# A causal mask in a decoder block: added to the scores by a second matmul instead of multiplied into the exponentials

**Trace summary.** One profiled execution on the slowest core, in us unless ns is written; L12 is line 12 of the kernel. 1 busy time (PEld: TensorE's weight loads), 2 busy tenths in 40 slices (PEclk: granted clock), 3 DMA queues, 4 the chain that ended last, 5 costly groups with the idle time before them and its releaser, 6 DMA issues.

```text
span 3252.8 us, 49057 instructions; the slowest of 8 cores (3225.5 to 3252.8 us)
## 1 busy us (share of the span) xinstructions
PE 3041.0 (93%) x16529; PEld 1508.9 (46%) x16844; DVE 1572.7 (48%) x2631; ACT 1063.2 (33%) x1904; POOL 741.8 (23%) x660
## 2 busy tenths in 40 slices
PE   5889899999989999999999989999999998999898
PEld 2445555555554444444444434444444443444343
DVE  7677655555553115666665132166666530001554
ACT  4676666666664222122222011122222210112111
POOL 4412211111111330122222111122222221110333
PEclk8999999999999999999999999999999998999999
DMA  8322111110333788454444667755655566666762
GB/s 213 90 52 47 29 30 26 22 34 7 70 110 94 196 198 195 86 91 89 82 89 83 148 164 188 153 99 87 90 87 85 89 113 143 136 132 145 200 166 100
DMA packets 86370, 346.25 MB, mean 106 GB/s; under 512 B 9104, under 2 KB 17552, under 8 KB 70128
## 3 DMA queue, kind: packets, MB, share of 16 engines
q0 software_dynamic: 28768, 177.68, 32.6%
q1 hardware_dynamic: 57360, 165.42, 16.3%
HBM read 455.72 MB, written 64.49 MB: 160 GB/s over the span
## 4 chain that ended last, share of the span: by engine, by line
PE 77%; DVE 7%; DMA 7%; issue 4%; ACT 3%; SPq 1%; POOL 1%; DVEq 0%; ACTq 0%; another core or an unknown queue 0%; POOLq 0%
PE psall L786 30%; PE psall L828 13%; PE psall L734 7%; PE psall L600 6%; PE psall L848 6%; DMA arena<-hbuf 3%; PE psall L684 3%; PE psall L666 3%; PE psall L766 3%; PE psall L620 2%; DMA arena<-w_down 2%; DMA arena<-xT 1%; DVE arena L1089 1%; PE psall L866 1%; ACT arena L915 1%
## 5 line engine op out<-in xcount | busy, mean ns | idle before, releaser
L786 PE MATMUL psall<-arena 128*128 128x512 bf16 x4500 | 989.6, 380 | 11.7 <-DVE arena L1244 6.2
L786 PEld LDWEIGHTS psall<-arena 128*128 128x128 bf16 x4592 | 449.9, 98 | 551.2 <-issue 11.6
L828 PE MATMUL psall<-arena 128*128 128x512 bf16 x2760 | 614.2, 382 | 35.0 <-DMA arena<-w_down 32.1
L600 PE MATMUL psall<-arena 128*128 128x512 bf16 x1534 | 460.9, 384 | 12.1 <-DVE arena L1089 8.5
L828 PEld LDWEIGHTS psall<-arena 128*128 128x128 bf16 x2816 | 276.8, 98 | 372.0 <-issue 46.2
L937 ACT ACTIVATE arena<-psall 128x512 bf16<-128x512 f32 (+3 forms) x640 | 316.0, 533 | 183.1 <-PE psall L666 142.9
L982 ACT ACTIVATE arena<-psall 128x512 f32<-128x512 f32 x246 | 146.7, 597 | 673.0 <-PE psall L786 669.4
L1333 DVE TENSOR_TENSOR arena<-psall,arena 128x512 f32<-128x512 f32 x64 | 41.2, 686 | 541.6 <-PE psall L828 440.5
L684 PE MATMUL psall<-arena 128*128 128x129 bf16 x2176 | 226.1, 221 | 25.6 <-DVE arena L1156 22.8
L1393 POOL TENSOR_TENSOR arena<-arena 128x512 bf16<-128x512 f32 x100 | 118.3, 1183 | 554.1 <-DVE arena L1096 386.5
L848 PE MATMUL psall<-arena 128*128 128x512 bf16 x1004 | 227.3, 382 | 13.6 <-DVE arena L1349 12.5
(11 more groups left out here) (162 smaller groups left out, 3194.9 us busy)
## 6 DMA issues: line engine op xcount, KB each, us to landing
arena<-hbuf SPq DMA_DIRECT2D x96, 512.0 KB, 7.0
arena<-w_gate POOLq DMA_DIRECT2D x44, 1024.0 KB, 9.6
arena<-w_up POOLq DMA_DIRECT2D x44, 1024.0 KB, 9.7
arena<-w_down POOLq DMA_DIRECT2D x64, 704.0 KB, 8.1
hbuf<-arena SPq DMA_DIRECT2D x64, 512.0 KB, 5.4
arena<-w_in POOLq DMA_DIRECT2D x17, 1024.0 KB, 8.3
arena<-xT SPq DMA_DIRECT2D x16, 1024.0 KB, 9.3
arena<-xT SPq DMA_DIRECT2D x32, 512.0 KB, 7.0
```

The lines of the kernel that those rows point to most:

```text
L600: mm = pe.matmul(ps[b], lhsT=wB[wi % 3][:, k, c0:c0 + 128], rhs=uT[:, k, tc * 512:tc * 512 + 512], start=k == 0, stop=k == 15)
L786: mm = pe.matmul(ps[bank], lhsT=weights[:, k0 + k, c0:c0 + 128], rhs=u[:, k, :], start=first and k == 0, stop=done and k == 7, skip_group_ ...
L828: mm = pe.matmul(ps[bb[t]], lhsT=wd[q % 3][:, f % 22, :], rhs=aT[:, f, t * 512:t * 512 + 512], start=f == 0, stop=f == NF - 1)
```

**Old kernel.**

| what | value |
|---|---|
| time, median of 3 runs | 3252.74 us (3252.45 to 3771.62) |
| profiled execution: time; span of its slowest core | 3254.61 us; 3252.8 us |
| spans of the eight cores | 3225.5 to 3252.8 us |
| busy over the span | PE 93%, DVE 48%, ACT 33%, POOL 23% |
| heads with two maps, 371 to 1010 us: busy | PE 580.88, ACT 415.75, DVE 368.83, POOL 100.07 us of 639 |
| granted clock of PE there | 1.00; 0.94 from 930 to 1010 us |

**Computes.**

```python
sc = jnp.einsum('bqhcd,bkhcd->bhcqk', qblk, k) * scale
sc = jnp.where(dist >= 0, sc - slopes[:, None, None, None] * dist, -jnp.inf)
pr = jax.nn.softmax(sc, axis=-1)                 # (B,H,2,BLOCK,S)
attn = pr[:, :, 0] - lam * pr[:, :, 1]
return jnp.einsum('bhqk,bkhe->bqhe', attn, v32)
```

**Patch.** The mask's table now holds 0 and -30000 instead of 1 and 0. After the score matmul of a diagonal tile a second one, with the identity as weights and the mask as 128 moving columns, adds it to the first 128 columns in PSUM; the exponentials below the diagonal then come out as zero. VectorE's multiplication and its semaphore are gone, and the value step waits for the exponential alone. The list of steps is the same.

```diff
-                        pe.matmul(ps[b][:, 0:N], lhsT=dk[h % 2][m][:, j * 128:j * 128 + 128], rhs=dq[h % 2][m][:, q0:q0 + N],
-                                  start=True, stop=True).then_inc(s_sc, 1)
+                        mm = pe.matmul(ps[b][:, 0:N], lhsT=dk[h % 2][m][:, j * 128:j * 128 + 128], rhs=dq[h % 2][m][:, q0:q0 + N],
+                                       start=True, stop=j < 4 * c, skip_group_check=True)
+                        if j >= 4 * c:
+                            w.wait_ge(d_cb, 16)
+                            mm = pe.matmul(ps[b][:, 0:128], lhsT=ident, rhs=maskb, start=False, stop=True, skip_group_check=True)
+                        mm.then_inc(s_sc, 1)
...
-                        if j >= 4 * c:
-                            w.wait_ge(s_mask, (h * 4 + c) * 8 + m * 4 + j - 4 * c + 1)
-                        else:
-                            w.wait_ge(s_exp, i + 1)
+                        w.wait_ge(s_exp, i + 1)
...
-                    elif kind == 'score':
-                        i, h, c, m, j, b = p[1:]
-                        if j >= 4 * c:
-                            e = ebuf[i % 6][:, 0:128]
-                            w.wait_ge(d_cb, 16)
-                            w.wait_ge(s_exp, i + 1)
-                            dve.tensor_tensor(out=e, in0=e, in1=maskb, op=ALU.mult).then_inc(s_mask, 1)
...
-    tb_c = np.concatenate([np.where(q - k >= 0, 1.0, 0.0), np.eye(128)], axis=1).astype(np.float32)
+    tb_c = np.concatenate([np.where(q - k >= 0, 0.0, NEG), np.eye(128)], axis=1).astype(np.float32)
```

More of the change, by code:

```diff
@@ L546, in build_nc @@
         s_vm, s_vout = sem("s_vm"), sem("s_vout")
-        s_sc, s_add, s_exp, s_mask, s_val = sem("s_sc"), sem("s_add"), sem("s_exp"), sem("s_mask"), sem("s_val")
+        s_sc, s_add, s_exp, s_val = sem("s_sc"), sem("s_add"), sem("s_exp"), sem("s_val")
         s_den, s_rec, s_oev = sem("s_den"), sem("s_rec"), sem("s_oev")
```

**Estimate beforehand.** TensorE was taken to bound the two-map heads, 580.88 of 639 us busy. Added matmuls cost 14.5 us, removed waits return 17: 2.5 to 3 us faster, 3249.5 us, 8 times in 10 between 3242 and 3258.

**Effect.** New time over old: 0.9925, so faster.

The kernel after took 3229.35 us in the median of 5 runs (3225.97 to 3238.14); the ratio to the kernel before is 0.9925, with a 95% interval of 0.99 to 0.9949, some 24 us of 3252.74. (Some executions of every kernel have one die at a lower clock; comparisons and the times of the experiments leave those out.)

The account below looks back on a forecast made before the run.

Parts of the forecast that it names:

- 256 matmuls add 14.5 us: Two-map heads, diagonal tiles: 256 matmuls of 128 columns at 57 ns each, weight loads hidden, add about 14.5 us of TensorE.
- the value matmuls' wait for VectorE's multiplication: Two-map heads: of 22.8 us in 29 waits, four fifths (18 us) go, less 1 us for waits that move.
- The step that failed first: VectorE's queue, two-map heads: multiplications stood behind evictions; what counts is that value matmuls no longer wait for them.
- Its example: Value matmul at 548.40: an eviction of 0.69 us went before the multiplication; TensorE waited 1.38 us, some 1.3 would go.
- The second step: TensorE, two-map heads: value matmuls waited 22.8 us in 29 waits for multiplications; four fifths, 18 us, taken as recoverable.
- The third step: Diagonal tiles of the two-map heads: every added matmul counts on TensorE, 57 ns each, about 14.5 us for 256.
- VectorE's 256 multiplications as mere work: Two-map heads: removing 256 multiplications of 225 ns each is worth nothing as work, because VectorE has room.
- the prediction's strongest case for a slower kernel: ScalarE, fuller in the last two heads, mostly takes over the waits: 9 us back against 14.5, 3258 us; no chance given.
- The later stages: Stages behind the two-map heads: bound by TensorE too, they only shift.

**Why the prediction was wrong.**

The prediction said: 256 matmuls add 14.5 us, the value matmuls' wait for VectorE's multiplication gives back 17 us, so about 3 us faster. The kernel became 24 us faster. The direction and the kind of both terms were right; both sizes were off, and for the larger one half of the mechanism was missing.

**The main cause.** The multiplications by the mask waited for ScalarE's exponentials at the head of VectorE's in-order queue, 128.5 us in all, and everything behind them waited too: the evictions of a finished map, which free the PSUM banks that the next map's value matmuls need, and the normalisation before the transposes. The stretch of these heads took 637.0 us before the change and 613.0 us after it. With 256 multiplications put back into VectorE's queue after the change, waiting for nothing, it took 612.9 us. When each only had to wait for its exponential, and no one waited for it, it took 631.9 us: 19.0 us from that wait alone. When the value matmuls also waited for them, 644.5 us: 12.6 us more. The change removed both, 31.6 us by these two steps (measured with the second matmuls in place). The removed wait was thus sized at 17 us and measured 31.6.

**What it paid.** With the value matmuls' wait and VectorE's wait in place, the second matmuls lengthened the stretch from 637.0 to 644.5 us, 7.5 us; taking them out of the kernel after shortened it from 613.0 to 602.4 us, 10.6 us. The gain is 31.6 - 7.5 = 24.1 us along the first path, by construction the 637.0 less 612.9.

**The step that failed first: what a late multiplication holds up.** The prediction saw multiplications standing behind evictions in VectorE's queue, and counted only the value matmuls' wait for their own mask. It put at nothing the evictions that stood behind multiplications. (Of the 81 multiplications that VectorE began within 30 ns of the work before, only 8 came right behind a map's eviction, and 47 behind another multiplication.) Its example was a value matmul, the first of a map, that stood still for 1.38 us and by the profile waited for a multiplication. There the eviction of the map before started 2.75 us after that map's last value matmul, because two multiplications of the next map stood ahead of it, for which VectorE idled 2.25 us; after the change it started after 0.62 us, and the pause was gone. The profile named the multiplication because the matmul waits for the eviction and for the multiplication, and this one came last; with the value matmul's wait for it taken out the pause was still 1.13 us, and the eviction was named. The sign stood in the profile before: VectorE idle for 128.5 us at a line, with work behind it that others need. The Trainium skill states on its page "PSUM — Partial Sum Buffer", section "Engine vs sequencer instructions", that VectorE's queue is strict FIFO; this trace agrees: the reciprocal that opens this eviction started 2.47 us behind the map's last value matmul, and 0.33 us behind it once no multiplication stood ahead.

**The second step: the size of the waits.** The prediction took the value matmuls' waits from the profile's list, 22.8 us in 29 waits, which holds only the idle time after a matmul's modelled end. A value matmul has 220 ns in the profile, yet the next one starts 57 ns after it, so about 160 ns of each pause don't count as idle, and shorter pauses don't show at all. Taken as the time between two starts less the first matmul's columns at 2.4 GHz, the pauses before value matmuls were 41.7 us before and 12.9 after; those before transposes, scores and other matmuls 48.2 and 39.0 us. So 28.8 us went where the prediction took 17, and 9.2 us where it took nothing: 38 us of pauses less, against 13.6 us of columns more, which is the 24 us again (about 1 us of it is a shorter piece at TensorE's lower clock, 6.8 us instead of 10.2). The page "Trainium Kernel Development and Optimization" of the Trainium skill, section "Performance Expectations", warns that matmul busy time is a bad metric of how close a kernel is to its limit, because matmuls are pipelined. Here the idle time beside that busy time hid some 11 of the 38 us: the waits listed for TensorE fell from 49.6 to 22.4 us, by 27.

**The third step: the price.** 57 ns for each second matmul was right from start to start. But TensorE has 52 to 90 us of such pauses in this stretch, 18 to 22 us of them before scores, and the added matmuls ran partly where TensorE had stood still: 4 of the 14.7 us vanished in the kernel after, 7 beside the waits of before. Most of that was before scores, where the pauses fell from 21.7 to 18.8 us and from 21.9 to 18.0 us.

**What held.** VectorE's 256 multiplications as mere work are worth nothing (612.9 against 613.0 us), and matmuls added or removed move the stretch (7.5 and 10.6 us for 14.7), though not in full. ScalarE did not take the waits over, as the prediction's strongest case for a slower kernel had it: only 1.3 us of the value matmuls' listed waits after are for exponentials. The later stages only shifted: 2233.5 us behind the stretch before, 2235.9 after, in the mean of the cores.

**What to carry to other kernels.**

An operation that waits for a third engine in the middle of an in-order queue delays everything behind it, not just its own consumer; look for lines where an engine stands idle long, and list what is ready behind them and who needs it. Moving such an operation onto the engine that makes the data (here a second, accumulating matmul) removes a hop and unblocks the queue, and may pay even on the engine that bounds the stage, as it did here. Size waits of a pipelined engine by the starts of its instructions, not by the idle column.

**What the runs showed of the hardware.**

A second matmul into the same PSUM bank, with other weights, right behind the first, took 57 ns for its 128 columns (53.3 ns at 2.4 GHz). Here are a score of 384 columns, its second matmul and the next one, in the kernel after:

```profile
533.06 0.33 PE L666 MATMUL psall<-arena 128*128 128x384 bf16 x1
533.22 0.22 PE L670 MATMUL psall<-cb 128*128 128x128 bf16 x1
533.28 0.27 PE L620 MATMUL psall<-arena 128*128 128x256 bf16 x1
```

From start to start that is 0.16 us for 384 columns and 0.06 us for 128; the second matmul's own weight load, 98 ns (the median of 256), ran while the score did. The Trainium skill's page "TensorE: Matmul & The Clock Gate" gives about 81 ns for a sustained stream of weight loads and matmuls of 128 columns (section "Back-to-back issue gap") and 55.8 ns for matmuls alone (section "Wait — 56ns, not 53.3ns?"); the 57 ns here, weight loads among them, stand by the second figure, though these are single matmuls between others, and no run here has a long stream of 128 columns.
